# Moving weight splits, weight loads and small inverses inside the gated delta rule stage

## The chip, the cores and the metric

The program runs on one core of a Trainium2 chip. The metric is the device time of one execution in microseconds (us). Three executions of the kernel before took 2763.74, 2757.8 and 2757.72 us; the median is 2757.8 us. The engines are named as the profile names them: PE is TensorE (matrix products), ACT is ScalarE, DVE is VectorE, POOL is GpSimd, SP is SyncE, whose instructions here only start DMA transfers.

## The reference

The whole program is a stack of mixers and feed-forward layers over 528 tokens (16 meta tokens and 512). The stage that the change touches is the recurrence of the first mixer, a gated delta rule with 16 value heads and 8 query and key heads of width 128. Cut to what matters:

```python
def chunk_gated_delta_rule(q, k, v, g, beta):
    '''S_t = a_t (I - b_t k_t k_t^T) S_{t-1} + b_t k_t v_t^T, o_t = S_t^T q_t (S: dk x dv).'''
    cum = jnp.cumsum(g, axis=-1)
    decay = jnp.exp(jnp.where(causal, cum[..., :, None] - cum[..., None, :], -jnp.inf))
    k_beta = k * beta[..., None]
    a = jnp.where(strict, jnp.einsum('bhnid,bhnjd->bhnij', k_beta, k) * decay, 0.0)
    rhs = jnp.concatenate([v * beta[..., None], k_beta * jnp.exp(cum)[..., None]], axis=-1)
    sol = lax.linalg.triangular_solve(a + eye, rhs, left_side=True, lower=True, unit_diagonal=True)
    u, w = sol[..., :dv], sol[..., dv:]
    attn = jnp.einsum('bhnid,bhnjd->bhnij', q, k) * decay
    def step(state, xs):
        v_new = u_c - jnp.einsum('bhck,bhkv->bhcv', w_c, state)
        o = jnp.einsum('bhck,bhkv->bhcv', q_c, state) + jnp.einsum('bhij,bhjv->bhiv', attn_c, v_new)
        state = state * last_c[..., None, None] + jnp.einsum('bhck,bhcv->bhkv', k_c, v_new)
...
    o = rms_norm(o, w_norm) * jax.nn.silu(z.reshape(b, t, GDN_V_HEADS, GDN_HEAD_DIM).astype(jnp.float32))
```

Beside the recurrence the layer needs z, a projection of the normed input by 2048 columns of weights, which is used only after the recurrence.

## The kernel before

**Weights.** All projection weights come in half blocks of 256 columns, 1,024 KB each. SP loads a half block into raw (`next_load`, `load`). ACT copies it, rounded, into whi (`act_split`, L305), and DVE writes the difference into wlo (`dve_split`, L312). PE multiplies by both halves in three terms (`pe_hb`, L289). whi and wlo have two slots. In this stage raw has one slot only, since the other holds tiles of the recurrence, so a half block can be loaded only when the one before it has been split by DVE: `next_load(n)` has SP wait for that on the semaphore w_lo. Half blocks are numbered from HB_GDN_OUT below as +0, +1 and so on.

**Halves.** The 528 tokens are cut into five chunks of 106. For each chunk the 16 heads are worked in two turns of eight, a half. So there are ten halves, t = 0 to 9, one after another, because the state g_S goes from chunk to chunk. Two groups of four heads (x = 0, 1) follow each other inside a half. The z projection is laid between: two of its eight half blocks are multiplied ahead of half 0 and one in each of the halves 0 to 5 (z = t + 2, `z_block`). Halves 6 to 9 have no z block.

**A half on PE** (`half` in `pe_gdn`): transposes of v (L903) and of k (L911), k times state (L916, which waits for ACT's copy g_VT of the transposed v), the z block (L289), then three merges (l = 0, 1, 2), each with a transpose of g_U (L939; not in the first), a product by g_AT (L948) and a product (L958); then the solution (L965), products for the next halves (L880, L890), the output (L977, L978) and the state's increment (L981). The first merge's L958 also waits for the z output, since it writes the same bank.

**A half on DVE** (`half` in `dve_gdn`), in the order of the code: g_KD; g_EC times q, which waits for the transfer of the decay rows (L1131); the residual (L1117); the split of half block t + 3; z output (L1111) with the small inverse in between; then for every merge the copy of PE's product into g_U (L1145, L1147), with the last inverse after the first of them; g_TV; the matrices g_AT of half t + 2; the new state (L1161) with g_AN of the next half (L1057). In the halves without z block the small inverse stands behind the copies of the first merge, and the last inverse behind those of the second.

**The inverse of the next half.** The triangular matrices are inverted in 16 x 16 blocks. For the half t + 1, SP writes g_AT out to memory (`blocks_out`, L1252), reads it back with the blocks side by side into g_X (`blocks_in`, L1256), DVE inverts them (`small_inverses`, from L1064, and `last_inverses`, ending in L1104), SP brings them back (`blocks_back`, L1262 and L1266), and POOL spreads them over g_U and g_TV (`expand`, L1186). `small_inverses` waits for the g_X transfer. `cum_rows` (L1242) brings g_D for a later half and `decay_rows` (L1245) g_EC for the next one, issued once the output of the half is done.

**Order.** Nothing here is ordered by a scheduler. Each engine runs its instructions in the order in which the code issues them, and waits at semaphores. That holds for SP too: a DMA behind a waiting one is not issued. All the transfers named above go through SP's one queue.

Of the kernel before, what the change touches and what calls it, by code (L numbers as in the profile page):

```python
# [25 lines left out]
HALVES = 2 * NCH  # L26
# [22 lines left out]
N_Z = 8  # L49
# [66 lines left out]
def build_program(nc, A, out):  # L116
    with ExitStack() as ctx:
# [875 lines left out]
        def act_gdn(act):  # L993
# [6 lines left out]
            def half(t):  # L1000
# [3 lines left out]
                if t == 0:  # L1004
                    act_split(act, HalfBlock(HB_GDN_OUT + 3))
# [21 lines left out]
            decays(1)  # L1027
            for t in range(HALVES):
                half(t)

        def dve_gdn(dve):
# [89 lines left out]
            def half(t):  # L1121
# [13 lines left out]
                if t + 3 < N_Z + 2:  # L1135
                    dve_split(dve, HalfBlock(HB_GDN_OUT + t + 3))
                if z < N_Z:
                    z_out(z, 0)
                    small_inverses(t + 1)
                    z_out(z, 1)  # L1140
                for l in range(MERGES):
# [7 lines left out]
                    if more and l == 0 and z >= N_Z:  # L1149
                        small_inverses(t + 1)  # L1150
                    if more and l == (0 if z < N_Z else 1):
                        last_inverses(t + 1)
# [5 lines left out]
                for x, g in groups_of(t):  # L1158
# [4 lines left out]
                    if more:  # L1163
                        decayed(t + 1, x)

# [11 lines left out]
            for x in range(2):  # L1177
                decayed(0, x)
            for t in range(HALVES):
                half(t)  # L1180
# [42 lines left out]
        def sp_gdn(sp, load):  # L1223
# [29 lines left out]

            def blocks_in(t):
                sp.wait_ge(S("g_dX"), 16 * (5 * t + 2))
                sp.dma_start(g_X[0:X_ROWS, 0:BLK * BLK].rearrange("p (r c) -> p r c", c=BLK), blocks_a).then_inc(S("g_dX"), 16)  # L1256
                if t < HALVES - 1:
                    cum_rows(t + 1)
# [25 lines left out]
            blocks_in(0)  # L1284
# [6 lines left out]
            blocks_out(1)  # L1291
            for t in range(HALVES):
                z = t + Z_EARLY
                if t < HALVES - 1:
                    blocks_in(t + 1)
                if t + 3 < N_Z + 2:
                    next_load(HB_GDN_OUT + t + 4)
# [5 lines left out]
                if z >= N_Z:  # L1303
                    n = 2 * (z - N_Z)
                    sp.wait_ge(S("z_out"), 16 * 2 * N_Z)
                    sp.dma_start(z_a[:, n:n + 2, :], scr_z[n:n + 2].rearrange("n p t -> p n t")).then_inc(S("z_in"), 16)
                if t < HALVES - 2:
                    blocks_out(t + 2)
                if t < HALVES - 1:
                    sp.wait_ge(S("g_o"), nth(t, 1))  # L1310
                    decay_rows(t + 1)
            sp.wait_ge(S("z_in"), 16 * 4)
# [13 lines left out]
        def act_gdn_z(act):  # L1326

            for t in range(2 * N_Z):
                act.wait_ge(S("z_in"), 16 * (4 if t < N_Z else 6))
# [16 lines left out]
        def dve_gdn_out(dve):  # L1346
# [19 lines left out]
            dve.wait_ge(S("z_in"), 16 * 6)  # L1366
# [1222 lines left out]
```

## Time and profile before

| what | value |
|---|---|
| median of three executions | 2757.8 us |
| the profiled execution, its own time | 2763.74 us |
| its span, first to last instruction | 2761.9 us |
| PE, DVE, ACT, POOL busy | 2573.1, 1450.2, 795.2, 254.2 us |
| PE's share of the chain that ended last | 84% |
| DVE's share of it | 9% |
| mean granted PE clock | 0.930 |

The page counts an engine as busy while an instruction of it runs. The chain that ended last is followed back from the end of the execution: at each step to what released the instruction. A group of instructions is one line of the code on one engine; its row gives busy time, the mean of one instruction in ns, and the idle time ahead of them with what ended most of it. The granted clock is a share of full speed, at which PE runs at 2.4 GHz. In the timeline a bracket at the end of a row gives the idle time ahead of it and what released it; a row without one did not wait.

### The profile page before, as it was taken

The numbers are of one execution on the slowest core, as the hardware profiler recorded it, in microseconds if no ns is written. First come the engines' busy times: TensorE is split into PE (matmuls) and PEld (weight loads), VectorE is DVE, ScalarE is ACT, GpSimd is POOL, SyncE is SP. The second block draws the span as 40 slices with busy tenths as digits, with TensorE's granted clock in tenths as the row PEclk, the third lists the DMA queues.
The fourth block names the chain that finished last, engine by engine and source line by source line (L and its number), as shares of the span: only waits on it lengthen the run. The fifth ranks groups of instructions, "written<-read, shape, count | busy, mean of one in ns | idle before, by whom it ended". The sixth has DMA issues, their size and how long they took to land.

```text
span 2761.9 us, 39882 instructions
## 1 busy us (share of the span) xinstructions
PE 2573.1 (93%) x16152; PEld 2256.9 (82%) x16152; DVE 1450.2 (53%) x1964; ACT 795.2 (29%) x1031; POOL 254.2 (9%) x206
## 2 busy tenths in 40 slices
PE   6998999888999999989997999998996788899998
PEld 6997999878999999989886888886884445688886
DVE  6676677762553443542464666667216364434433
ACT  5322222224231221331222322222223353323322
POOL 1000233320010000100100100002003100100001
PEclk9997999895999999999886999998997899899999
DMA  3222433332122222222101345543220000122221
GB/s 126 80 88 66 104 82 85 84 68 79 62 79 93 89 91 91 91 93 77 46 0 45 119 164 177 171 156 113 99 91 16 0 0 15 61 94 102 93 92 61
DMA packets 91969, 230.90 MB, mean 84 GB/s; under 512 B 59994, under 2 KB 61612, under 8 KB 67668
## 3 DMA queue, kind: packets, MB, share of 16 engines
q1 hardware_dynamic: 86320, 197.04, 22.3%
q10 hardware_dynamic: 5540, 32.30, 3.4%
q8 instruction: 82, 1.34, 0.2%
q14 instruction: 27, 0.22, 0.0%
HBM read 217.67 MB, written 11.64 MB: 83 GB/s over the span
## 4 chain that ended last, share of the span: by engine, by line
PE 84%; DVE 9%; ACT 3%; issue 2%; DMA 1%; DVEq 0%; ACTq 0%; POOL 0%; POOLq 0%; SPq 0%
PE ps L289 64%; PE ps L453 2%; PE ps L479 1%; PE ps L965 1%; PE ps L293 1%; PE ps L2160 1%; PE ps L948 1%; PE ps L958 1%; PE ps L2142 1%; DVE g_tmp L1092 1%; PE ps L1609 1%; DMA g_EC<-scr_g 1%; PE ps L1610 1%; DVE a_mx L2226 1%; PE ps L978 1%
## 5 line engine op out<-in xcount | busy, mean ns | idle before, releaser
L289 PE MATMUL ps<-xa_hi,whi 128*128 128x264 f32 (+1 forms) x2512 | 656.1, 320 | 42.5 <-DVE wlo L312 19.8
L289 PE MATMUL ps<-xa_lo,whi 128*128 128x264 f32 (+1 forms) x2512 | 651.6, 319 | 0.0
L289 PE MATMUL ps<-xa_hi,wlo 128*128 128x264 f32 (+1 forms) x2512 | 649.5, 318 | 0.0
L312 DVE TENSOR_TENSOR wlo<-raw,whi 128x2048 fp32r<-128x2048 f32 x161 | 369.9, 2298 | 256.6 <-ACT whi L305 256.6
L289 PEld LDWEIGHTS ps<-xa_hi,whi 128*128 128x128 f32 x2512 | 419.2, 191 | 85.1 <-issue 33.1
L305 ACT ACTIVATE whi<-raw 128x2048 fp32r<-128x2048 f32 x161 | 307.5, 1910 | 586.4 <-PE ps L289 580.7
L289 PEld LDWEIGHTS ps<-xa_lo,whi 128*128 128x128 f32 x2512 | 418.8, 191 | 29.8
L289 PEld LDWEIGHTS ps<-xa_hi,wlo 128*128 128x128 f32 x2512 | 418.0, 191 | 30.1
L289 PE MATMUL ps<-xb_hi,whi 128*128 128x264 f32 (+1 forms) x1280 | 385.2, 341 | 7.4 <-DVE xb_lo L1726 5.6
L289 PE MATMUL ps<-xb_lo,whi 128*128 128x264 f32 (+1 forms) x1280 | 386.1, 342 | 0.0
L289 PE MATMUL ps<-xb_hi,wlo 128*128 128x264 f32 (+1 forms) x1280 | 384.3, 341 | 0.0
L289 PEld LDWEIGHTS ps<-xb_hi,whi 128*128 128x128 f32 x1280 | 220.9, 189 | 42.5 <-DVE xb_lo L1726 7.4
L289 PEld LDWEIGHTS ps<-xb_hi,wlo 128*128 128x128 f32 x1280 | 221.0, 189 | 27.7
L289 PEld LDWEIGHTS ps<-xb_lo,whi 128*128 128x128 f32 x1280 | 220.8, 189 | 27.7
L364 POOL TENSOR_TENSOR n_sq<-n_sq 128x512 f32<-128x512 f32 (+1 forms) x42 | 78.7, 1875 | 1404.6 <-ACT n_sq L374 1402.5
L647 DVE TENSOR_TENSOR h<-ps,h 128x528 f32<-128x528 f32 (+1 forms) x88 | 61.4, 697 | 189.3 <-PE ps L289 189.3
L584 ACT ACTIVATE xb_hi<-m_y 128x512 fp32r<-128x512 f32 (+1 forms) x96 | 61.1, 637 | 304.6 <-DVE m_y L624 280.4
L627 DVE TENSOR_TENSOR xb_lo<-m_y,xb_hi 128x512 fp32r<-128x512 f32 (+1 forms) x96 | 67.0, 698 | 67.5 <-ACT xb_hi L584 67.5
L649 DVE SCALAR_TENSOR_TENSOR h<-ps,b_mod,h 128x512 f32<-128x512 f32 x40 | 30.0, 750 | 123.3 <-PE ps L289 123.3
L758 DVE SCALAR_TENSOR_TENSOR conv_acc<-conv_in,par,conv_acc 128x528 f32<-128x528 f32 x96 | 73.8, 769 | 11.3 <-DVE conv_acc L755 0.2
L621 DVE SCALAR_TENSOR_TENSOR m_act<-ps,rstd 128x528 f32<-128x528 f32 (+1 forms) x64 | 44.5, 696 | 50.1 <-PE ps L289 48.4
L1017 ACT ACTIVATE g_B<-ps 106x424 f32<-106x424 f32 (+1 forms) x60 | 28.6, 477 | 104.0 <-PE ps L948 103.1
(387 smaller groups left out, 2977.3 us busy)
## 6 DMA issues: line engine op xcount, KB each, us to landing
raw<-weights SPq DMA_DIRECT2D x161, 1024.0 KB, 4.9
mod_w<-weights_mod ACTq DMA_DIRECT2D x24, 1024.0 KB, 4.9
g_EC<-scr_g SPq DMA_DIRECT2D x10, 424.0 KB, 5.2
scr_z<-z_st SPq DMA_DIRECT2D x16, 264.0 KB, 4.2
g_D<-scr_g SPq DMA_DIRECT2D x10, 371.0 KB, 5.8
scr_a<-g_AT SPq DMA_DIRECT2D x10, 318.0 KB
h<-x_in ACTq DMA_DIRECT2D x4, 528.0 KB, 8.2
z_a<-scr_z SPq DMA_DIRECT2D x4, 528.0 KB, 4.6
```

Of the source, the lines that this page charges most:

```text
L289: mm = pe.matmul(ps[:, at_ + step * c + bank, 0:tn], w[:, hb.slot, k, c * P:(c + 1) * P], x[:, k, t0:t0 + tn], start=(k == 0 and n == 0), ...
L305: act.activation(whi[:, hb.slot], raw[:, hb.raw_slot], ACT.Copy).then_inc(S("w_hi"), 1)
L312: dve.tensor_tensor(wlo[:, hb.slot], raw[:, hb.raw_slot], whi[:, hb.slot].bitcast(F32), ALU.subtract).then_inc(S("w_lo"), 1)
L364: pool.tensor_tensor(flat(sq[:, 0], pieces), flat(sq[:, 0], pieces), flat(sq[:, k], pieces), ALU.add)\
L453: mm = pe.matmul(ps[0:size, 4, bass.ds(i * (2 * heads) + (j * n * heads + first * heads), heads)], sq[:, buf, t:t + size], ones[:, 0:1] if ...
L584: act.activation(flat(xb_hi[:, t], pieces), flat(m_y[:, c], pieces), ACT.Copy).then_inc(S("two_hi"), 1)
L621: dve.scalar_tensor_tensor(cols(m_act[:, c], pieces), pair(c, pieces), 0.0, cols(rstd, pieces), ALU.max, ALU.mult)\
L627: dve.tensor_tensor(flat(xb_lo[:, t], pieces), flat(m_y[:, c], pieces), flat(xb_hi[:, t], pieces).bitcast(F32), ALU.subtract).then_inc(S(" ...
L647: ins = dve.tensor_tensor(x, pair(c, pieces), x, ALU.add)
L649: ins = dve.scalar_tensor_tensor(x, pair(c, pieces), scale(2 * j + c), x, ALU.mult, ALU.add)
L758: ins = dve.scalar_tensor_tensor(conv_acc[:, c, :], x, w, conv_acc[:, c, :], ALU.mult, ALU.add)
L1017: act.activation(g_B1[rows, 4 * x:4 * x + 4, 0:n], ps[rows, 4 * x, 0:4 * CH].rearrange("p (a t) -> p a t", a=4)[:, :, 0:n], ACT.Copy).then ...
```

## The change

The change moves instructions of the stage; it computes the same values.

- ACT splits half block +3 ahead of half 0 instead of behind the g_VT copies of half 0.
- DVE splits half block +3 at the end of its prologue, and half block t + 4 at the very end of half t (t = 0 to 5), instead of half block t + 3 behind the residual of half t.
- `small_inverses(t + 1)` stands straight behind the residual in every half, ahead of both z outputs and of the first g_U copies. `last_inverses(t + 1)` stands behind the first merge's copies in every half.
- SP: `blocks_in` is merged into `blocks_out`, and `cum_rows` stands between the two transfers of it. `blocks_out(t + 1)` is issued at the start of half t, behind `decay_rows(t)` and `next_load`, instead of at the end of half t - 1 ahead of `decay_rows(t)`. `next_load` of half block t + 5 stands at the end of half t.
- z_a is read back in one transfer in half 6 instead of four in halves 6 to 9, and the counts of the semaphore z_in follow.

```diff
@@ act_gdn
-                if t == 0:
-                    act_split(act, HalfBlock(HB_GDN_OUT + 3))
...
             decays(1)
+            act_split(act, HalfBlock(HB_GDN_OUT + 3))
             for t in range(HALVES):
                 half(t)
@@ dve_gdn
                 for x, g in groups_of(t):
                     residual(t, x, g)
-                if t + 3 < N_Z + 2:
-                    dve_split(dve, HalfBlock(HB_GDN_OUT + t + 3))
+                if more:
+                    small_inverses(t + 1)
                 if z < N_Z:
                     z_out(z, 0)
-                    small_inverses(t + 1)
                     z_out(z, 1)
...
-                    if more and l == 0 and z >= N_Z:
-                        small_inverses(t + 1)
-                    if more and l == (0 if z < N_Z else 1):
+                    if more and l == 0:
                         last_inverses(t + 1)
...
                     if more:
                         decayed(t + 1, x)
+                if z < N_Z:
+                    dve_split(dve, HalfBlock(HB_GDN_OUT + z + 2))
...
             for x in range(2):
                 decayed(0, x)
+            dve_split(dve, HalfBlock(HB_GDN_OUT + 3))
@@ sp_gdn
                     sp.dma_start(rows_a[s, :, 0:CH], g_AT[t % 2][s, :, :]).then_inc(S("g_dX"), 16)
-
-            def blocks_in(t):
+                if t < HALVES - 1:
+                    cum_rows(t + 1)
                 sp.wait_ge(S("g_dX"), 16 * (5 * t + 2))
                 sp.dma_start(g_X[0:X_ROWS, 0:BLK * BLK].rearrange("p (r c) -> p r c", c=BLK), blocks_a).then_inc(S("g_dX"), 16)
-                if t < HALVES - 1:
-                    cum_rows(t + 1)
...
             next_load(HB_GDN_OUT + 3)
             z_store(1, 1)
-            blocks_out(1)
+            next_load(HB_GDN_OUT + 4)
             for t in range(HALVES):
                 z = t + Z_EARLY
                 if t < HALVES - 1:
-                    blocks_in(t + 1)
-                if t + 3 < N_Z + 2:
-                    next_load(HB_GDN_OUT + t + 4)
+                    blocks_out(t + 1)
                 if z < N_Z:
                     z_store(z, 0)
                     z_store(z, 1)
                 if t < HALVES - 1:
                     blocks_back(t + 1)
-                if z >= N_Z:
-                    n = 2 * (z - N_Z)
-                    sp.wait_ge(S("z_out"), 16 * 2 * N_Z)
-                    sp.dma_start(z_a[:, n:n + 2, :], scr_z[n:n + 2].rearrange("n p t -> p n t")).then_inc(S("z_in"), 16)
-                if t < HALVES - 2:
-                    blocks_out(t + 2)
-                if t < HALVES - 1:
                     sp.wait_ge(S("g_o"), nth(t, 1))
                     decay_rows(t + 1)
+                if z < N_Z:
+                    next_load(HB_GDN_OUT + z + 3)
+                if z == N_Z:
+                    sp.wait_ge(S("z_out"), 16 * 2 * N_Z)
+                    sp.dma_start(z_a[:, :, :], scr_z[0:N_Z].rearrange("n p t -> p n t")).then_inc(S("z_in"), 16)
```

Below is what stands in a row on two engines, before and now. First SP around the start of a z half, before: raw is the load of a half block, scr_a and g_X are blocks_out and blocks_in, g_D and g_EC the rows for the decays, z_st the z outputs, scr_b and g_blk blocks_back.

```order
L1252 DMA scr_a<-g_AT_94 96x8x106
L1252 DMA scr_a<-g_AT_94 10x8x106
L1245 DMA g_EC<-scr_g 128x8x106
L1256 DMA g_X<-scr_a 56x16x16
L1242 DMA g_D_102<-scr_g 112x8x106
L2272 DMA raw<-weights 128x2048
L1237 DMA scr_z<-z_st_103 128x528
```

The same place now:

```order
L1244 DMA g_EC<-scr_g 128x8x106
L2263 DMA raw<-weights 128x2048
L1251 DMA scr_a<-g_AT_94 96x8x106
L1251 DMA scr_a<-g_AT_94 10x8x106
L1241 DMA g_D_102<-scr_g 112x8x106
L1255 DMA g_X<-scr_a 56x16x16
L1236 DMA scr_z<-z_st_103 128x528
```

The load has moved from behind g_X to ahead of scr_a, g_EC ahead of both, and g_D ahead of g_X.

Then SP between halves 6 and 7, now, where the one z_a transfer stands:

```order
L1244 DMA g_EC<-scr_g 128x8x106
L1303 DMA z_a<-scr_z 128x8x528
L1251 DMA scr_a<-g_AT_94 96x8x106
L1251 DMA scr_a<-g_AT_94 10x8x106
L1241 DMA g_D_102<-scr_g 112x8x106
L1255 DMA g_X<-scr_a 56x16x16
```

DVE in half 8, the last with an inverse to make and without z block. Before, from the residual to the copies of the second merge (the 56-row instructions up to 56x4x4 are the small inverse):

```order
L1117 SCALAR_TENSOR_TENSOR g_VT<-ps,g_tok,g_VT 106x128 x8
L1145 COPY_PREDICATED g_U<-g_maskU,ps 106x4x106 x2
L1064 COPY g_X<-ones 56x16
L1072 TENSOR_TENSOR g_tmp<-g_X 56x8
L1075 TENSOR_TENSOR g_X<-g_X,g_tmp 56x4x2
L1072 TENSOR_TENSOR g_tmp<-g_X 56x8
L1075 TENSOR_TENSOR g_X<-g_X,g_tmp 56x4x2
L1092 TENSOR_TENSOR g_tmp<-g_X 56x64 x2
L1096 TENSOR_REDUCE g_P_91<-g_tmp 56x16 x2
L1092 TENSOR_TENSOR g_tmp<-g_X,g_P_91 56x64 x2
L1096 TENSOR_REDUCE g_X<-g_tmp 56x4x4 x2
L1145 COPY_PREDICATED g_U<-g_maskU,ps 106x4x106 x2
```

Now:

```order
L1116 SCALAR_TENSOR_TENSOR g_VT<-ps,g_tok,g_VT 106x128 x8
L1063 COPY g_X<-ones 56x16
L1071 TENSOR_TENSOR g_tmp<-g_X 56x8
L1074 TENSOR_TENSOR g_X<-g_X,g_tmp 56x4x2
L1071 TENSOR_TENSOR g_tmp<-g_X 56x8
L1074 TENSOR_TENSOR g_X<-g_X,g_tmp 56x4x2
L1091 TENSOR_TENSOR g_tmp<-g_X 56x64 x2
L1095 TENSOR_REDUCE g_P_91<-g_tmp 56x16 x2
L1091 TENSOR_TENSOR g_tmp<-g_X,g_P_91 56x64 x2
L1095 TENSOR_REDUCE g_X<-g_tmp 56x4x4 x2
L1143 COPY_PREDICATED g_U<-g_maskU,ps 106x4x106 x2
L1091 TENSOR_TENSOR g_tmp<-g_X 56x512
```

The first merge's copies now stand behind the small inverse, and the last inverse (from 56x512) follows them directly.

## Rows read from the trace of the kernel before

**Rows 1.** the page: chain by line; the group of the VectorE splits
```profile
PE ps L289 64%; PE ps L453 2%; PE ps L479 1%; PE ps L965 1%; PE ps L293 1%; PE ps L2160 1%; PE ps L948 1%; PE ps L958 1%; PE ps L2142 1%; DVE g_tmp L1092 1%; PE ps L1609 1%; DMA g_EC<-scr_g 1%; PE ps L1610 1%; DVE a_mx L2226 1%; PE ps L978 
...
L312 DVE TENSOR_TENSOR wlo<-raw,whi 128x2048 fp32r<-128x2048 f32 x161 | 369.9, 2298 | 256.6 <-ACT whi L305 256.6
```

**Rows 2.** stretches: length, busy us (count) by engine, clock, DMA; halves 3, 7
```profile
412.62:449.49 36.87, 35.96 (x319) 34.58 (x318) 25.51 (x51) 9.61 (x18) 12.09 (x9) 0.95 0.36 85
553.09:583.28 30.19, 25.86 (x222) 24.41 (x222) 20.83 (x46) 7.70 (x16) 10.22 (x8) 0.89 0.37 76
```

**Rows 3.** chain of waits: start us, length us, what; halves 0 and 4
```profile
303.47 1.81 PE ps L916 x16
...
318.51 1.62 PE ps L958 x16
...
464.45 1.62 PE ps L958 x16
...
470.60 1.08 DVE g_U L1145 x2
...
474.37 1.96 PE ps L965 x16
```

**Rows 4.** chain of waits, halves 6 and 7
```profile
529.12 2.60 DVE wlo L312
531.72 0.56 DVE g_U L1145
...
553.09 5.81 DMA g_EC<-scr_g
...
562.11 0.56 DVE g_U L1145
...
568.82 0.63 DVE g_U L1145
...
573.67 3.16 PE ps L965 x16
```

**Rows 5.** timeline of VectorE, small inverse of half 3, both ends
```profile
422.02 0.25 DVE L1064 COPY g_X<-ones 56x16 f32<-56x16 f32 x1
...
425.64 0.33 DVE L1096 TENSOR_REDUCE g_X<-g_tmp 56x16 f32<-56x64 f32 x2
```

**Rows 6.** timeline of ScalarE, start of half 0
```profile
302.63 1.09 ACT L1003 ACTIVATE g_VT<-ps 106x512 f32<-106x512 f32 x2 [10.06 <-PE ps L903]
308.18 1.92 ACT L305 ACTIVATE whi<-raw 128x2048 fp32r<-128x2048 f32 x1 [4.46 <-DMA raw<-weights]
```

**Rows 7.** prologue: SP queue, VectorE; then DMA issues (KB, us to landing)
```profile
300.38 0.43 SPq L2272 DMA_DIRECT2D raw<-weights  x1
...
304.07 0.84 SPq L1252 DMA_DIRECT2D scr_a<-g_AT  x2
310.37 0.31 SPq L1256 DMA_DIRECT2D g_X<-scr_a  x1
...
313.48 0.17 DVE L1064 COPY g_X<-ones 56x16 f32<-56x16 f32 x1 [0.45 <-DMA g_X<-scr_a]
...
315.45 0.33 DVE L1096 TENSOR_REDUCE g_X<-g_tmp 56x16 f32<-56x64 f32 x2
...
raw<-weights SPq DMA_DIRECT2D x1, 1024.0 KB, 5.4
...
z_b<-scr_z SPq DMA_DIRECT2D x1, 2112.0 KB, 9.3
```

**Rows 8.** timeline of the SyncE queue ahead of half 4
```profile
445.15 0.82 SPq L1252 DMA_DIRECT2D scr_a<-g_AT  x2
...
448.60 0.31 SPq L1256 DMA_DIRECT2D g_X<-scr_a  x1
```

**Rows 9.** timeline of GpSimd, expansions ahead of halves 4 and 6
```profile
448.16 2.09 POOL L1186 TENSOR_TENSOR g_TV<-g_blk,g_diag 106x896 f32<-106x896 f32 x1
...
521.82 2.10 POOL L1186 TENSOR_TENSOR g_TV<-g_blk,g_diag 106x896 f32<-106x896 f32 x1
```

More of the change, by code:

```diff
@@ L1283, in sp_gdn @@
             blocks_out(0)
-            blocks_in(0)
             z_store(0, 0)
@@ L1302, in sp_gdn @@
                     blocks_back(t + 1)
-                if z >= N_Z:
-                    n = 2 * (z - N_Z)
-                    sp.wait_ge(S("z_out"), 16 * 2 * N_Z)
-                    sp.dma_start(z_a[:, n:n + 2, :], scr_z[n:n + 2].rearrange("n p t -> p n t")).then_inc(S("z_in"), 16)
-                if t < HALVES - 2:
-                    blocks_out(t + 2)
-                if t < HALVES - 1:
                     sp.wait_ge(S("g_o"), nth(t, 1))
                     decay_rows(t + 1)
-            sp.wait_ge(S("z_in"), 16 * 4)
+                if z < N_Z:
[3 more added lines that the diff above has]
+                    sp.dma_start(z_a[:, :, :], scr_z[0:N_Z].rearrange("n p t -> p n t")).then_inc(S("z_in"), 16)
             for name in ENGINES:
@@ L1328, in act_gdn_z @@
             for t in range(2 * N_Z):
-                act.wait_ge(S("z_in"), 16 * (4 if t < N_Z else 6))
+                act.wait_ge(S("z_in"), 16 if t < N_Z else 48)
                 z = z_a[:, t, :] if t < N_Z else z_b[:, t - N_Z, :]
@@ L1365, in dve_gdn_out @@
             low(KT - 1)
-            dve.wait_ge(S("z_in"), 16 * 6)
+            dve.wait_ge(S("z_in"), 48)
             for j in range(4):
```

## The prediction

> **What bounds the kernel now.** I read the page's chain of waits first. TensorE's L289 projections hold 64% of it [rows 1], but most of them lie outside the edited stage, the gated delta rule from 272 us to 641 us. So I read its ten halves one by one.
>
> A half that still has a z block (halves 0 to 5) is a TensorE chain almost throughout: the z block, the first merge's two products, the second of them (L958) at 464.45 in half 4. TensorE is busy 35.96 of 36.87 us in half 3 [rows 2, 3]. VectorE, with 25.51 us busy, has room. Of its steps only the last inverse and its copies stand in the chain, and the change leaves those where they are in such a half.
>
> The halves without a z block (6 to 9) have another bound. Half 7 takes 30.19 us with TensorE busy 25.86 [rows 2]. Its chain begins with the g_EC transfer (553.09, 5.81 us), goes through VectorE's residual to the first g_U copy at 562.11, and then through the merges, with VectorE's last inverse between 569.45 and L965 at 573.67 [rows 4].
>
> So two things decide: what newly stands ahead of the first g_U copy on VectorE, and whether the g_X transfer, for which small_inverses waits, still comes ahead of need. It does now: in half 3 the small inverse starts at 422.02 and its row names no wait [rows 5].
>
> **Part 1: ACT's early split in half 0.** The split of half block +3 moves ahead of the g_VT copies. Its load was issued at 300.38 and ACT could split from 308.18 on, 7.8 us later; the copies ran from 302.63, before it, 0.54 us each [rows 6, 7]. Now they wait behind it: 308.18 + 1.92 = 310.10, first copy done at 310.64. TensorE's L916 waits for that copy and the whole z block is queued behind L916, which started at 303.47 [rows 3]. That is +7.2 us, and nothing hides it, since every later TensorE instruction of the half stands behind.
>
> **Part 2: the queue that SP works off.** next_load now stands ahead of blocks_out, and it waits for the VectorE split that ends a half; g_D moves ahead of g_X too. Before half 4, blocks_out was issued at 445.15 and g_X at 448.60, 3.45 us behind it [rows 8]. Now the load waits for the split. I let the split start when GpSimd's expansion, which also reads SBUF, is over: 448.16 + 2.09 = 450.25 [rows 9]; if it need not wait for that it starts 0.7 us earlier. It takes 2.30 [rows 1], so the load goes at 452.6.
>
> Then g_X comes in three steps. The load lands 5.4 us after its issue, the usual figure in this stage [rows 7]. Blocks_out is through 2.2 us behind a load: in the prologue the load landed at 308.18 and g_X, which waits for blocks_out, was issued at 310.37, though blocks_out had gone at 304.07 (6.3 us, not 3.45) [rows 6, 7]. g_X itself took 3.1 us (310.37, VectorE released at 313.48) [rows 7]. Together 10.7 us. Bounds: if blocks_out does not suffer from the load, 0.4 + 3.45 + 3.1 = 7.0; if the load takes the prologue's 7.8 and g_D ahead adds about 1, 14.1. I take 10.7: the prologue is the one place where blocks_out follows a load at all.
>
> The Trainium skill ("DMA: Bandwidth & Descriptors", section "Two DMAs through the same engine are not ordered") says that descriptors of one queue start in order on a DMA engine but are pipelined, and that nothing orders transfers across the 16 engines. By its first half g_X is as late as computed; by its second it could come after 7.0 us, which is the overlap rival below. The 6.3 us of the prologue lean to the first half.
>
> **z halves 1 to 5.** g_X lands at 452.6 + 10.7 = 463.3. small_inverses takes 3.95 us (422.02 to 425.97) [rows 5] and now comes ahead of both z outputs, the first of which takes 0.65. So 467.9, against L958 at 464.45, which waits for that output: +3.45 us a half, 17.3 for five. Bounds: 0 (g_X by 459.8) and +6.9. The split itself costs nothing: it fills VectorE's wait for g_EC. If it outlasts that wait, the residual comes later by at most its 2.3 us, and the z block of TensorE covers that.
>
> **Half 0.** The split ends at 310.10 + 2.30 = 312.4, load 312.45, g_X 323.15, small inverse and z output to 327.75. L958 stood at 318.51 [rows 3], moved by part 1 to 325.7, so +2.05 more: 9.25 together. Bounds 7.2 and 12.7.
>
> **Half 6.** Before, the split stood between residual and g_U (529.12, 2.60 us) and the copy came at 531.72 [rows 4]. Now it starts when the expansion ends, 521.82 + 2.10 = 523.92 [rows 9], and ends at 526.2; the load goes at 526.3, g_X lands at 537.0, and with no z block between, the small inverse stands bare ahead of g_U: 540.95, +9.2. Given back: the last inverse now runs beside the second merge. From the second-merge copy to L965 it was 573.67 - 569.45 = 4.2 us, against 474.37 - 471.68 = 2.7 in a half where that order already holds [rows 3, 4], so -1.5. Net +7.7. With g_X in time: -2.6 for the split, +2.3 for a small inverse without GpSimd beside it (313.48 to 315.78) [rows 7], -1.5, so -1.8. The upper bound is +11.1.
>
> **Half 7.** z_a is now one transfer of 2,112 KB right behind g_EC and ahead of blocks_out; z_b, as large, took 9.3 us [rows 7]. 553.5 + 9.3 + 2.2 + 3.1 = 568.1, small inverse to 572.05, against 562.11: +9.95 - 1.5 = +8.45. With g_X in time +0.8 (2.3 - 1.5).
>
> **Half 8.** Only g_EC stands ahead of blocks_out, no load, so g_X comes in time and the small inverse is bare: +0.8. Half 9 has no next half and stays.
>
> **Sum.** 9.25 + 17.3 + 7.7 + 8.45 + 0.8 = 43.5 us. The profiled execution took 2763.74 us (span 2761.9), so 2807.2 on it. It lies 5.9 us above the median of 2757.8; the terms are waits and do not scale with that, so I forecast 2757.8 + 43.5 = 2801.3, say 2801.
>
> **Rivals.**
> First, the waits cost TensorE its clock as well. For: half 3, with little idle time, has a granted clock of 0.95, and half 7, with 4.3 us of it, 0.89 [rows 2]; the same sixteen L965 take 1.96 us in half 4 and 3.16 in half 7 [rows 3, 4], so part of them ran at 1.2 and not at 2.4 GHz. Half 3's missing 0.05 is 1.8 of its 36.87 us. If each of the nine touched halves loses that much more, it is +16: 2817. Against: some of these waits will be short. The Trainium skill ("TensorE: Matmul & The Clock Gate", Part 1) says that a gate lowers TensorE's clock by how busy it has lately been, which speaks for this rival.
> Second, the transfers overlap. Then g_X is never late, and what stays is part 1 and the bare inverses: 7.2 - 1.8 + 0.8 + 0.8 = 7.0, or 2765. Against: the 6.3 us.
> Third, faster. The place is the raw tile of block +3. If it is there when ACT has finished its prologue, part 1 costs nothing, and with overlap as well the sum is 7.0 - 7.2 = -0.2; with g_X so early the z outputs never hold TensorE, and if three of the z halves regain the 1.8 us of clock it is -5.6; the small inverse covered in halves 7 and 8 too, by another 4.6, ends at -10.2, or 2748. It decides from the tile landing by 302, 6 us sooner than it did. Against: its load still goes only when block +2 is split, and landed at 308.18 [rows 6, 7].
>
> **Chances.** The forecast (g_X late, clock nearly kept) 0.66; the clock rival 0.19; overlap 0.12; faster 0.03. The forecast's own range is 2785 to 2820. For 8 in 10 I take 2776 to 2822: the low end keeps the cases where g_X is late by half as much, the high end the cheaper part of the clock rival. About 0.3%, 8.3 us, is what a measurement of this kernel can tell from no change; the overlap case lies partly within it, so slower 0.90, within 0.07, faster 0.03.
>
> **What would show it.** Right: g_VT copies near 310.1 behind a split on ACT; in the prologue and in halves 1 to 6 VectorE's small inverse waiting for the g_X transfer, and L958 coming late behind it; halves 1 to 5 near 40 us each, half 7 near 38.6. Wrong: g_X issued some 4 us behind blocks_out although the load is ahead of it, or a small inverse without a wait. Each z half where that holds takes 3.45 us from the sum, halves 6 and 7 some 8 to 9 each. If the granted clock of the z halves falls to 0.9, the first rival has come on top.

## The result: slower by 1.6%, and the profile after

The changed kernel took 2803.95 us (median of four executions, 2797.1 to 2812.22), the kernel before 2758.12 us beside it. The ratio is 1.0163, 95% interval 1.0132 to 1.0194. The forecast was 2801 us. The profiled execution has a span of 2807.7 us against 2761.9, so 45.8 us more.

On the page, the two lines that answer to [rows 1], the chain by line and the VectorE splits:

```profile
PE ps L289 60%; DMA scr_a<-g_AT 2%; PE ps L453 2%; PE ps L479 1%; PE ps L958 1%; DVE wlo L312 1%; PE ps L965 1%; PE ps L293 1%; PE ps L2151 1%; PE ps L948 1%; PE ps L2133 1%; PE ps L1600 1%; PE ps L1601 1%; DMA g_X<-scr_a 1%; DVE a_mx L2217 1%
...
L312 DVE TENSOR_TENSOR wlo<-raw,whi 128x2048 fp32r<-128x2048 f32 x161 | 373.6, 2320 | 261.6 <-ACT whi L305 261.6
```

The projections have fallen from 64% of the chain to 60%; blocks_out (scr_a) is in it with 2% and g_X with 1%. The splits are as long as before (2320 ns for 2298).

All of the growth lies in the stage. Its ten halves, from one g_EC issue to the next (the last ends with the z_b issue), took 368.48 us before and take 415.20 now; what follows is 2120.8 us in both. The stretches of after, first the whole stage, then halves 1, 3, 6, 7 and 8, answer to [rows 2]: length, busy us (count) of PE, PEld, DVE, ACT and POOL, granted clock, DMA share, GB/s.

```profile
271.70:686.90 415.20, 354.11 (x2968) 339.55 (x2968) 252.39 (x484) 93.60 (x169) 98.93 (x80) 0.88 0.31 71
345.97:387.43 41.46, 37.44 (x318) 35.99 (x318) 27.12 (x49) 9.59 (x17) 9.89 (x8) 0.92 0.32 74
425.89:466.56 40.67, 37.02 (x318) 35.72 (x318) 26.95 (x49) 9.59 (x17) 9.90 (x8) 0.92 0.31 76
550.45:588.31 37.86, 25.04 (x222) 23.57 (x222) 24.84 (x47) 7.68 (x16) 9.89 (x8) 0.82 0.32 67
588.31:626.16 37.85, 24.55 (x222) 23.27 (x222) 22.48 (x46) 7.68 (x16) 9.90 (x8) 0.82 0.38 97
626.16:658.72 32.56, 27.89 (x214) 26.38 (x214) 16.96 (x42) 6.79 (x14) 6.21 (x4) 0.79 0.19 34
```

The same stretch of the whole stage before:

```profile
272.62:641.10 368.48, 343.70 (x2968) 329.38 (x2968) 244.93 (x484) 93.86 (x169) 111.95 (x80) 0.93 0.34 80
```

Read both as length less PE's busy time. The same 2968 matmuls are busy for 354.11 us instead of 343.70: 10.4 us, at a clock of 0.88 instead of 0.93. The other 36.3 us are new idle time of PE (61.1 instead of 24.8). This split is the tool for all that follows, because the length of a half also moves with the clock, while its idle time repeats better: between after and the kernel that has only ACT's early split put back, halves 1 to 9 differ by up to 4.5 us in length and by at most 0.6 us in idle time. In us, from the same view:

| half | 0 | 1 | 2 | 3 | 4 | 5 | 6 | 7 | 8 | 9 | sum |
|---|---|---|---|---|---|---|---|---|---|---|---|
| length, before | 65.5 | 36.9 | 35.2 | 36.9 | 35.2 | 38.5 | 32.3 | 30.2 | 27.7 | 30.2 | 368.5 |
| length, after | 74.3 | 41.5 | 38.5 | 40.7 | 40.3 | 43.6 | 37.9 | 37.9 | 32.6 | 28.2 | 415.2 |
| idle, before | 2.4 | 0.9 | 0.9 | 0.9 | 0.9 | 0.9 | 6.2 | 4.3 | 3.8 | 3.5 | 24.8 |
| idle, after | 9.4 | 4.0 | 2.9 | 3.7 | 2.9 | 4.5 | 12.8 | 13.3 | 4.7 | 3.0 | 61.1 |
| forecast of the growth | 9.25 | 3.45 | 3.45 | 3.45 | 3.45 | 3.45 | 7.7 | 8.45 | 0.8 | 0 | 43.5 |
| idle grew by | 7.0 | 3.1 | 2.0 | 2.7 | 2.0 | 3.6 | 6.6 | 9.0 | 0.9 | -0.5 | 36.3 |

Of the 10.4 us of busy time, 1.7 lie in half 0, 8.5 in halves 1 to 5 and 0.2 in halves 6 to 9 together, although those four have 15.9 us of the new idle time. So the second price, in the clock, was paid in the z halves.

What PE and DVE wait for in the stage, from the list of waits of after (engine and line, releaser: us in total, times, longest):

```profile
DVE g_X L1063 <- DMA g_X<-scr_a: 46.3, 9, 5.9
...
PE ps L939 <- DVE g_U L1143: 33.1, 15, 13.0
...
PE ps L958 <- DVE z_st L1110: 15.5, 5, 3.7
...
PE ps L916 <- ACT g_VT L1003: 7.5, 1, 7.5
```

The small inverse waits for g_X in all nine halves that have one; in before it waited once in the stage, for 0.45 us [rows 7]. Behind it PE waits for z_st five times (halves 1 to 5) and for the first g_U copies in halves 6 to 8.

One z half in full, half 1 of after, by the chain of waits (start us, length us, what):

```profile
346.02 1.06 POOL g_S L1215
347.17 0.69 DVE g_S L1157
347.86 0.51 DVE g_AN L1056
348.37 2.90 DVE wlo L312
351.28 0.35 SPq L2263
351.73 0.38 SPq L1251
352.15 6.89 DMA scr_a<-g_AT
359.06 2.12 DMA g_X<-scr_a
361.20 0.71 DVE g_X L1063
361.93 0.81 DVE g_tmp L1071
362.77 0.95 DVE g_X L1074
363.74 0.93 DVE g_tmp L1071
...
366.18 0.63 DVE z_st L1110
366.94 2.60 PE ps L958 x16
```

g_EC went at 345.97. The split ends at 351.27, the load goes at once (351.28), blocks_out behind it (351.73), g_X at 359.06. The small inverse runs from 361.20 to 366.1, and PE's L958 comes after a wait of 3.61 us. Its 16 products then take 2.60 us, where they took 1.62 [rows 3]: the clock has fallen in the wait.

### The profile page after: what moved, and what is told of

The parts are those of the page before. It is cut to its first block, busy times and chain, and to the rows that moved or that the text cites. A ratio compares the mean times of both kernels' runs of the same rounds, so it can differ in the third digit from the quotient of the medians.

```text
span 2807.7 us, 39879 instructions
## 1 busy us (share of the span) xinstructions
PE 2582.4 (92%) x16152; PEld 2266.7 (81%) x16152; DVE 1457.9 (52%) x1964; ACT 794.9 (28%) x1031; POOL 241.2 (9%) x206
## 4 chain that ended last, share of the span: by engine, by line
PE 79%; DVE 11%; DMA 4%; ACT 3%; issue 2%; SPq 0%; DVEq 0%; POOL 0%; ACTq 0%; POOLq 0%
PE ps L289 60%; DMA scr_a<-g_AT 2%; PE ps L453 2%; PE ps L479 1%; PE ps L958 1%; DVE wlo L312 1%; PE ps L965 1%; PE ps L293 1%; PE ps L2151 1%; PE ps L948 1%; PE ps L2133 1%; PE ps L1600 1%; PE ps L1601 1%; DMA g_X<-scr_a 1%; DVE a_mx L2217 1%
## 5 line engine op out<-in xcount | busy, mean ns | idle before, releaser
L312 DVE TENSOR_TENSOR wlo<-raw,whi 128x2048 fp32r<-128x2048 f32 x161 | 373.6, 2320 | 261.6 <-ACT whi L305 261.6
L584 ACT ACTIVATE xb_hi<-m_y 128x512 fp32r<-128x512 f32 (+1 forms) x96 | 61.1, 637 | 304.5 <-DVE m_y L624 280.3
L758 DVE SCALAR_TENSOR_TENSOR conv_acc<-conv_in,par,conv_acc 128x528 f32<-128x528 f32 x96 | 73.9, 769 | 11.3 <-DVE conv_acc L755 0.2
L958 PE MATMUL ps<-g_U,g_B 106*106 106x106 f32 (+1 forms) x480 | 54.1, 275 | 15.6 <-DVE z_st L1110 15.5
## 6 DMA issues: line engine op xcount, KB each, us to landing
z_a<-scr_z SPq DMA_DIRECT2D x1, 2112.0 KB, 11.3
```

What stands on the lines that cost most here:

```text
L312: dve.tensor_tensor(wlo[:, hb.slot], raw[:, hb.raw_slot], whi[:, hb.slot].bitcast(F32), ALU.subtract).then_inc(S("w_lo"), 1)
L584: act.activation(flat(xb_hi[:, t], pieces), flat(m_y[:, c], pieces), ACT.Copy).then_inc(S("two_hi"), 1)
L758: ins = dve.scalar_tensor_tensor(conv_acc[:, c, :], x, w, conv_acc[:, c, :], ALU.mult, ALU.add)
L958: mm = pe.matmul(ps[first, 4 * x + 2, q * CH:q * CH + m], g_B1[second, 4 * x + q, first], g_U[second, 4 * x + q, second], start=True, stop ...
```

## The experiments

Each kernel was timed beside the kernel before on the same chip, on four chips in all (median of before there 2760.1, 2760.1, 2760.4 and 2762.1 us); ratios are to that.

### Undoing the change part by part

**ACT's early split back where it was (from after).**

```diff
 (ACT, half t, behind the g_VT copies)
+                if t == 0:
+                    act_split(act, HalfBlock(HB_GDN_OUT + 3))
 (ACT, ahead of half 0)
-            act_split(act, HalfBlock(HB_GDN_OUT + 3))
```

> The changed kernel, with ScalarE's split of half block +3 back behind the g_VT copies of half 0. Queue theory (the load ahead of blocks_out makes g_X late, and every wait in half 0 ends at g_X): TensorE's z block of half 0 starts 7.2 us earlier, but L958 still waits for the z output behind the small inverse, so half 0 stays within 1 us of its 74.3 us and the time within 2 us of 2804. Stall theory (the 7.2 us at ScalarE are the cost of half 0): half 0 falls to 67 us and the time to 2797.

Measured: 2806.26 us, ratio 1.0159 (1.0136 to 1.0183), as slow as after. The wait at L916 is gone and its like stands at L958 (timeline of PE, in brackets the idle time ahead and what ended it):

```profile
326.00 3.18 PE L958 MATMUL ps<-g_U,g_B 106*106 106x106 f32 x16 [8.48 <-DVE z_st L1111]
```

Half 0 has 9.3 us idle instead of 9.4. The edit and SP's new order are two waits beside each other, and half 0 pays the longer one.

**ACT's early split alone (from before).** The edit is Part 1 of the prediction and nothing else.

> The kernel before, with ScalarE's early split for half 3 moved ahead of the g_VT copy of half 0, and nothing else of the change. Part 1 priced alone: the g_VT copy stands behind the landing of half 3's piece, TensorE waits about 7 us for it at L916, and blocks_out, g_X and the small inverse of half 0 are early enough to cover nothing of it: half 0 goes from 65.5 to about 72.7 us, halves 1 to 9 stay, the time is about 2765 to 2767 us (ratio 1.0026). Rival: the move costs nothing here either, since the wait at L958 shrinks by what the wait at L916 grows; half 0 stays at 65 to 67 us and the time at 2758 to 2760 us.

Measured: 2769.51 us, ratio 1.0034 (1.0018 to 1.005), +9.1 us. Half 0 went from 65.5 to 72.2 us; its idle time grew by 4.8, the rest is clock. (In the profiled execution the other halves ran at a better clock than in before, so that its stage is only 1.7 us longer; the medians of many executions carry the verdict.)

```profile
308.97 3.54 PE L916 MATMUL ps<-g_S,qkv 128*106 128x128 f32 x16 [4.87 <-ACT g_VT L1003]
```

The wait is the one that Part 1 names, and it is a price only while nothing later in half 0 is later still. Its size hangs on the landing: here ACT could start 5.5 us after the load's issue (301.01, 306.53), in after 8.2 us (298.54, 306.73), in before 7.8 [rows 6, 7].

**The load behind g_X (from after).**

```diff
             z_store(1, 1)
-            next_load(HB_GDN_OUT + 4)
             for t in range(HALVES):
...
                     blocks_out(t + 1)
+                if z <= N_Z:
+                    next_load(HB_GDN_OUT + z + 2)
...
-                if z < N_Z:
-                    next_load(HB_GDN_OUT + z + 3)
```

> The changed kernel, with next_load moved behind blocks_out and g_X in SP's order (half block t+4 at the start of half t); the one z_a transfer stays ahead of blocks_out of half 7. Queue theory: halves 1 to 5 return to 35.2 to 37.5 us each (together 22 us less than the changed kernel), half 0 keeps the 7.2 us of ScalarE's split and loses about 1.5, half 6 comes down by 6 to 32, half 7 stays near 38 because z_a is still ahead; time about 2774. Order theory (the small inverse ahead of the z outputs and of g_U, and not the queue, is the cost): halves 1 to 5 stay near 40 us and the time within 5 us of 2804.

Measured: 2776.45 us, ratio 1.0054 (1.0031 to 1.0077). Halves 1 to 5 have 0.9 us idle each, as before, and half 6 has 7.7 instead of 12.8. Half 0 keeps its 9.5. In half 7 z_a still stands ahead of blocks_out (idle 13.7). This one edit gives back 27 of the 46 us, as the queue theory had it.

**The same, with ACT's split back and z_a moved behind the last g_EC.**

```diff
+                if t == 0:
+                    act_split(act, HalfBlock(HB_GDN_OUT + 3))
...
-            act_split(act, HalfBlock(HB_GDN_OUT + 3))
...
-                if z == N_Z:
+                if t == HALVES - 2:
                     sp.wait_ge(S("z_out"), 16 * 2 * N_Z)
                     sp.dma_start(z_a[:, :, :], ...)
+            sp.wait_ge(S("z_in"), 16)
```

> As the run with the loads moved behind, and in addition ScalarE's split of block +3 back in half 0 and the z_a transfer moved to behind g_EC of half 9, where no blocks_out follows. What is left of the change is VectorE's order. Queue theory: half 0 back to 65.5 to 66 us, half 7 to 31, half 8 near 28.5; time 2757 to 2762. Order theory: half 7 and 8 stay at 36 or more; time above 2785. Clock theory (half of the loss is the clock and comes with any bare small inverse): halves 6 to 8 stay 2 us or more above the kernel before each, time 2764 to 2770.

Measured: 2773.39 us, ratio 1.0045 (1.0031 to 1.0059). Now that g_X comes early, ACT's edit is what half 0 pays: idle 3.3 instead of 9.5. Half 7 has 6.9 instead of 13.7. But halves 6 to 9 still have 23.5 us idle against 17.8 before. VectorE in half 7 of this kernel:

```profile
559.06 2.15 DVE L1117 SCALAR_TENSOR_TENSOR g_VT<-ps,g_tok,g_VT 106x128 f32<-106x128 f32 x8
562.22 0.28 DVE L1064 COPY g_X<-ones 56x16 f32<-56x16 f32 x1 [1.01 <-DMA g_X<-scr_a]
562.53 0.91 DVE L1072 TENSOR_TENSOR g_tmp<-g_X 56x8 f32<-56x8 f32 x1
563.48 0.93 DVE L1075 TENSOR_TENSOR g_X<-g_X,g_tmp 56x8 f32<-56x8 f32 x1
564.45 0.16 DVE L1072 TENSOR_TENSOR g_tmp<-g_X 56x8 f32<-56x8 f32 x1
...
566.05 1.14 DVE L1144 COPY_PREDICATED g_U<-g_maskU,ps 106x424 f32<-106x424 uint32 x2
```

Between residual and g_U copies stand 1.0 us of waiting and 3.8 of small inverse. PE's L939 waits 6.55 us for the copy. With no load at all ahead of blocks_out, g_X comes just late. The time lies in none of the three expected ranges: half 8 came back to 28.9 us, as the queue theory had it, but half 7 stayed at 35.6, as the order theory had it. And the time fell by 3 us only, where the idle time fell by 11.3: PE's busy time in the profiled stage rose from 340.7 to 347.0 us.

**And VectorE's order in the late halves as before.** From the kernel just told:

```diff
-                if more:
-                    small_inverses(t + 1)
                 if z < N_Z:
+                    small_inverses(t + 1)
                     z_out(z, 0)
...
-                    if more and l == 0:
+                    if more and l == 0 and z >= N_Z:
+                        small_inverses(t + 1)
+                    if more and l == (0 if z < N_Z else 1):
                         last_inverses(t + 1)
```

> The run with loads, ScalarE's split and z_a moved back, and in addition VectorE's order of the halves 6 to 9 as before: small inverse behind the first merge's g_U copies, last inverse behind the second's. What is left are the z halves' order, the splits at the end of a half, and blocks_out behind g_EC. If the bare small inverse behind a g_X that is only just in time is what half 7 (35.6 us) pays: half 7 falls to 30 to 31, TensorE idles 2 to 3 us there instead of 6.5, half 6 to 29.5 to 31 since its split stays away, time 2757 to 2763. If it is g_EC, slowed by blocks_out behind it: half 7 stays above 33, time above 2768.

Measured: 2756.8 us, ratio 0.9989 (0.9978 to 1.0), no difference from before. Idle in halves 6 to 9: 4.2, 3.9, 3.5, 3.9. This is the first theory of the expectation, a bare small inverse behind a g_X that is only just in time, though half 7 keeps 3.9 us idle and not 2 to 3. With this the account of the idle time closes: in the stage it goes 61.1 (after), 42.6 (load behind), 31.3 (ACT, z_a), 23.2 (late order), and was 24.8 in the kernel before. The time went 2804, 2776, 2773, 2757: it ends where the idle time does, but single steps of it also carry the clock, and are no price list.

### What makes g_X late

It can be the wait for the split, or the transfer that stands ahead. Three kernels tell them apart.

**The load on ScalarE's queue, at the same moment (from after).** SP still waits for the split, ACT issues the load, 0.01 us behind blocks_out's issue.

```diff
-                    next_load(HB_GDN_OUT + z + 3)
+                    sp.wait_ge(S("w_lo"), HB_GDN_OUT + z + 3)
 (ACT, half t, behind the g_VT copies)
+                if t + Z_EARLY <= N_Z:
+                    act.wait_ge(S("w_lo"), HB_GDN_OUT + t + 4)
+                    act_load(act, HB_GDN_OUT + t + 4)
```

> The changed kernel with the same load at the same moment, but started by ScalarE on its own DMA queue (behind its g_VT copies, after the same wait for the split); SP waits for that split too and then issues blocks_out. Queue order theory (blocks_out stands behind the load in SP's queue): blocks_out is through 3.5 to 4.5 us after its issue instead of 6.9, the small inverses of halves 1 to 5 end before the z block does, these halves return to 35 to 37.5 us, time about 2783. Shared engines theory (the two transfers split the same 16 DMA engines, whatever the queue): blocks_out takes 5.5 us or more and halves 1 to 5 stay at 38.5 us or more, time 2795 to 2806.

Measured: 2804.58 us, ratio 1.0173 (1.0151 to 1.0195), as after. From blocks_out's issue to g_X's it is 7.1 us on average over halves 1 to 5, against 7.3 in after and 3.6 in before. It is the shared engines theory, and its range: the place in SP's queue is not what delays blocks_out.

**Half the bytes (from after).**

```diff
-                load(n)
+                load(n, half=n >= HB_GDN_OUT + 4)
```

> The kernel after, where the loads of halves +4 to +10 bring only half their bytes (the other half of the data is left out, so the output is not the reference's). If the bytes that stand ahead of blocks_out on the shared DMA engines delay it, blocks_out is through some 5 to 5.5 us after its issue in halves 1 to 5 instead of 6.9, each of these halves is about 1.5 us shorter than in the kernel after, and the time is about 2794 to 2797 us. Rival: it is a fixed price of any transfer issued just ahead (its latency, or its place in SP's queue), then blocks_out still takes 6.9 us, the halves stay at 38.5 to 43.6 us and the time is that of the kernel after, 2801 to 2806 us.

Measured: 2804.22 us, ratio 1.0145 (1.0121 to 1.0168). The load lands in 4.6 us instead of 5.4, and from blocks_out's issue to g_X's it is 6.6 us instead of 7.3. So bytes count, but half of them take away 0.7 us and not 3.7. PE's idle time in the z halves fell by 1.9 us together, and the clock (0.84 in half 2) took that back. Neither side of the expectation is met in full.

**The wait kept, the load behind g_X (from after).**

```diff
-                    next_load(HB_GDN_OUT + z + 3)
+                    sp.wait_ge(S("w_lo"), HB_GDN_OUT + z + 3)
...
                     blocks_out(t + 1)
+                if z <= N_Z:
+                    next_load(HB_GDN_OUT + z + 2)
```

> The kernel after, where SP still waits for the VectorE split at the end of a half, as before, but issues the load only behind g_X, so that no load stands ahead of blocks_out. Separates the wait from the transfer. Theory: the transfer ahead costs blocks_out about 3.8 us (7.3 from its issue to g_X's against 3.5 in the kernel before), and the z halves are late by 2 to 3.6 us of idle time, so without the transfer g_X is in time there: blocks_out is through 3.5 us after its issue, halves 1 to 5 go back to 35 to 37 us each, the time is about 2780 us; half 0 and half 7 stay as in the kernel after. Rival: what blocks_out pays is not the load (g_EC in flight, or g_D behind it); then it still takes 6 to 7.3 us, the z halves stay at 38 to 42 us and the time is 2800 to 2806 us; then the wait for the split alone, 5.3 us after g_EC, is what the stage pays.

Measured: 2793.01 us, ratio 1.0097 (1.0066 to 1.0127), between both. Half 1 by the chain:

```profile
347.61 2.91 DVE wlo L312
350.54 0.30 SPq L1251
350.89 3.49 DMA scr_a<-g_AT
354.40 5.31 DMA g_X<-scr_a
359.74 0.70 DVE g_X L1063
```

Blocks_out is through in 3.9 us, near the 3.5 of the theory. But g_X, only 56 KB, takes 5.31 us instead of 2.12. Over the five z halves it took 2.6 to 5.5. The delay has moved from the first transfer to the second. Two large transfers are near it. The load goes 0.35 us behind g_X. And g_D (371 KB) was issued some 3.0 us ahead of it and lands 2.4 to 4.2 us after g_X's issue.

The kernel with the load behind g_X and no wait has the same load as close behind. Its half 1 (g_D, g_X and the load on SP, then the small inverse on VectorE):

```profile
348.97 0.30 SPq L1241 DMA_DIRECT2D g_D<-scr_g  x1
353.89 0.31 SPq L1255 DMA_DIRECT2D g_X<-scr_a  x1
354.25 0.50 SPq L2262 DMA_DIRECT2D raw<-weights  x1
...
356.04 0.24 DVE L1063 COPY g_X<-ones 56x16 f32<-56x16 f32 x1
```

The small inverse, which needs g_X, starts 2.15 us behind g_X's issue without a wait, and 2.2 to 2.3 us behind it in halves 2 to 5. There g_D went 4.9 to 5.1 us ahead and had only 0.5 to 2.1 us left. So a load right behind does not delay g_X by itself. What differs is how long g_D is still in flight; whether it delays g_X alone or only together with the load, no run separates.

Set side by side, from g_EC's issue to g_X's in the z halves: 1.6 us before, 13.1 after, 9.2 with the wait and no load ahead, 7.4 with neither. In that last kernel blocks_out still takes 6.9 us, since it goes 0.5 us behind g_EC (424 KB), and that delays it as much as a load does. So the wait for the split is 5.3 of the 13.1, and blocks_out costs 3.6 to 3.9 us on average with nothing large just ahead and about 7 with the load or g_EC ahead of it. With the wait kept, the z halves have 1.4 to 2.8 us idle (1.4 in half 3, where g_X took 2.6 us); with it removed as well, 0.9.

### Does a waiting TensorE lose its clock

**Sixteen products without use in the wait (from after).** In halves 1 to 5 PE computes 16 products of the identity ahead of the first merge's L958.

```diff
+                        if l == 0 and x == 0 and 0 < t and z < N_Z:
+                            for _ in range(16):
+                                pe.matmul(ps[0:CH, 0, 0:CH], ident[0:CH, 0:CH], ident[0:CH, 0:CH], start=True, stop=True)
```

> The changed kernel with sixteen extra 106x106 matmuls in each of the halves 1 to 5, placed where TensorE waits 3.6 us for the z output ahead of the first merge's L958 (3.3 us of work at full clock; their results are thrown away). Clock theory (the idle time itself lowers TensorE's clock, and that is some 2 us of each such half): granted clock of halves 1 to 5 from 0.88-0.96 to 0.95 or more, L958 and L939 behind the wait back to full speed, each half 1 to 2 us shorter, time about 2797. Rival (the wait alone is the cost): halves the same or up to 1 us longer, time 2804 to 2809.

Measured: 2810.65 us, ratio 1.0179 (1.0162 to 1.0197). In the profiled execution the stage is 9.5 us shorter (405.7), the z halves 197.0 instead of 204.5 us, their clocks 0.96 to 1.00 instead of 0.88 to 0.96, and L958 takes 1.71 us instead of 2.60. So there the lost clock is a consequence of the wait, not of something else in the change. The time did not follow: two new waits, 8.9 us together, stand in a later stage that no edit touches. The list of waits, 1000 to 1140 us:

```profile
PE ps L289 <- DVE wlo L312: 8.9, 2, 4.6
```

What brings them is open. As a whole this kernel shows no gain.

### A version that beats both

The experiments say that an early g_X and a late, covered small inverse are worth more than early splits. What else stands bare on VectorE's way to the first g_U copy is the g_EC product, whose result is needed only for the output. **From the kernel before, it moves behind the merges**, and half 6's split to the end of that half:

```diff
-                dve.wait_ge(S("g_ec"), 16 * (t + 1))
-                for x, g in groups_of(t):
-                    (g_EC times q)
                 for x, g in groups_of(t):
                     residual(t, x, g)
-                if t + 3 < N_Z + 2:
+                if z < N_Z:
                     dve_split(dve, HalfBlock(HB_GDN_OUT + t + 3))
...
+                dve.wait_ge(S("g_ec"), 16 * (t + 1))
+                for x, g in groups_of(t):
+                    (g_EC times q)
```

> The kernel before, with two moves on VectorE: the product of g_EC with q (and its wait for the g_EC transfer) stands behind the merges, ahead of g_TV, instead of ahead of the residual; the split that half 6 carries ahead of g_U stands at the end of half 6 (its load one half later). If the late halves are bound by g_EC as the chain says: halves 7, 8, 9 lose 1.5 to 2 us each and half 6 about 4, halves 1 to 5 nothing; time about 2748. Rival: TensorE's own L958 of the first merge and its lower clock bind as soon as g_EC is gone: 0 to 3 us less in all, 2755 to 2758.

Measured: 2752.07 us, ratio 0.9966 (0.9954 to 0.9978). The time lies between the theory (2748) and the rival (2755 to 2758). Half 6 has 2.0 us idle instead of 6.2, as expected; halves 8 and 9 have 1.7 less, half 7 only 0.4 less.

**On top of it, the last inverse is cut in two**, three of its four steps where it stood and the last, with the copy, behind the next merge's copies:

```diff
-            def last_inverses(t):
+            def last_inverses(t, part):
-                for step in range(4):
+                for step in (0, 1, 2) if part == 0 else (3,):
...
-                        last_inverses(t + 1)
+                        last_inverses(t + 1, 0)
+                    if more and l == (1 if z < N_Z else 2):
+                        last_inverses(t + 1, 1)
```

> The version with g_EC's product behind the merges, and in addition the last inverse cut in two on VectorE: its first three steps behind the g_U copies where it stood (2.8 us), its last reduce and the copy (1.05 us) behind the copies of the next merge. The chain shows the last inverse 0.8 us too long for TensorE's merge in a z half and 1.1 to 1.5 in halves 6 to 8: 0.8 x 6 + 1.2 x 3 = 8 us less, time about 2744. Rival: g_blk now lands later and GpSimd's expansion delays the state, so that the late halves gain nothing: 2747 to 2750.

Measured: 2741.07 us, ratio 0.9932 (0.9919 to 0.9945), some 19 us better than before and 63 better than after. Three us more came back than the 2744 expected. Every half loses idle time, the z halves going from 0.9 to 0.5 us, the stage from 24.8 to 11.8. Its row for the stage, in the columns of the first one above:

```profile
272.62:619.59 346.97, 335.14 (x2968) 320.75 (x2968) 237.41 (x484) 93.89 (x169) 100.75 (x80) 0.95 0.36 85
```

The clock of the stage is 0.95, the highest of the three such rows shown here.

## Why the prediction came out as it did

The total was 2.95 us off, but several terms were off by more and cancelled, so that it came so near is luck. That g_X comes late behind the load and z_a, and ACT's copies behind the split, is the mechanism that was forecast, and its signs were seen: copies behind the split on ACT, a wait for g_X in every half that makes an inverse, four of the five z halves within 1.6 us of 40 (half 5 took 43.6), half 7 at 37.9. The reason given for the late g_X was half wrong, and the step "clock nearly kept" failed. The sizes are these.

**Part 1.** L916 waited 7.5 us for g_VT where 7.2 was forecast, and the copies ran at 308.54 behind the split at 306.73. Alone, the edit costs 4.8 us of idle time. The forecast for half 0 (7.2, then +2.05) took the later of two waits. The 2.05 is not there (idle +7.0 in all): g_X was there at 321.08, where 323.15 had been worked out, and L958 starts at 326.36 without a wait. Undoing Part 1 alone changes nothing. The prediction's own numbers said so, as the end of the split is set by the raw tile and not by g_VT; "nothing hides it" holds only without Part 2.

**Part 2, the queue.** From g_EC to g_X the working gave 5.5 + 7.6 = 13.1 us, and 13.1 was measured. Of the 7.6 the reason was half wrong. It is not that SP's queue serves in order: the load on another queue, issued at the same moment, delays blocks_out as much. The Trainium skill ("DMA: Bandwidth & Descriptors", section "Issuing engines are not separate DMA queues") says that transfers of all issuing engines run on the same 16 DMA engines and interleave. The run with the load on ScalarE's queue agrees, with 7.1 us from blocks_out's issue to g_X's. The g_X transfer itself was mis-sized: 3.1 us was taken, 2.1 measured. The 3.1 is from the prologue [rows 7], where g_D and a load were issued right behind g_X; in after g_D goes ahead of it. That this is the reason was not tried by itself; a load 0.36 us behind g_X, in the kernel with the load moved behind, did not do the like (at most 2.3 us).

**z halves.** The small inverse was taken as 3.95 us and took 4.0 to 5.0 (4.5 on average). In halves 1, 3 and 5 three of its first steps take 0.8 to 0.95 us each instead of 0.16, in halves 2 and 4 two, as in the half that was read [rows 5]. That cancelled about half of the g_X term. PE's waits at L958 sum to 15.5 us for 17.3 forecast; 13.4 of it is net idle time.

**Half 6.** +6.6 of idle time for 7.7 forecast. g_X was there 15.4 us after g_EC's issue (550.45, 565.84), where 16.2 had been worked out.

**Half 7.** +9.0 for 8.45. With z_a in flight, blocks_out was through 13.1 us after g_EC's issue (588.31, 601.42), where 11.9 had been worked out; g_X then took 2.1 instead of 3.1. The chain of waits in half 7 of after:

```profile
588.74 0.58 SPq L1303
...
591.46 9.95 DMA scr_a<-g_AT
601.42 2.08 DMA g_X<-scr_a
...
608.49 1.66 PE ps L939 x8
```

**Half 8.** Idle +0.9 for 0.8. The reason "no load, so g_X in time" did not hold fully: g_X came 5.9 us behind blocks_out (626.64, 632.57), because g_EC is in flight, and VectorE waited 0.68 us for it. The half is 4.9 us longer all the same. Its clock is 0.79, and in the kernel with only ACT's split put back the same instructions ran at 0.94 in 28.1 us. Halves 8 and 9 together took 60.7 us in after, 57.6 there and 57.8 before, so what the change does to them is not more than about 3 us, and may be the 0.8.

**The rivals.** The clock rival is not excluded but present in part: 10.4 us of the stage's growth is the same matmuls taking longer, where the forecast had none and the rival 16. The size is not sharp. PE's busy time in the stage is 340.7 to 347.0 us in before and the four of its relatives whose z halves do not wait (ACT's split alone, load behind, ACT and z_a back, late order back), and 351.7 to 360.1 in the five kernels where they do. The sign that the prediction named, a clock of 0.9 in the z halves, was nearly met: 0.92 over the five, 0.88 in half 5. The forecast step "clock nearly kept" failed. It was masked by the terms of waiting, which were 7.2 us too high together (43.5 against 36.3). A forecast with the right sizes would have been 36.3 + 10.4 = 46.7. The overlap rival failed, since in no half did g_X come ahead of need, though its premise, that transfers do overlap, is true: it is by overlapping that they delay each other. Faster was never near.

## What to carry to other kernels

Ahead of a small transfer that somebody waits for, neither a wait nor a large transfer that is still in flight belongs, on this queue or another; look at the time from the event that frees the data to the landing. Of two waits side by side the longer one is paid: undoing one alone tells nothing of its price, so it needs a kernel in which the other is gone. And compare stretches by PE's idle time and busy time apart, since a new wait can be paid a second time in the clock.

## What the runs showed of the hardware

- Blocks_out (351 KB) was through 3.6 to 3.9 us after its issue with nothing large just ahead, 7.3 with a load of 1,024 KB issued 0.45 us ahead, 7.1 with that load issued at the same moment on ScalarE's queue, 6.6 with half of the load's bytes, and 6.9 when it went 0.5 us behind g_EC (424 KB).
- g_X (56 KB) took 2.1 us in after, at most 2.3 with a load issued 0.36 us behind it and g_D within 2.1 us of its landing, and 2.6 to 5.5 with such a load and g_D 2.4 to 4.2 us from its landing.
- PE's L958 took 2.60 us after a wait of 3.6 us, 1.71 with the wait filled by products without use, and 3.18 after one of 8.48 us.
- Tiny VectorE steps on 56 x 8 elements take 0.16 us or 0.8 to 0.95 us. In half 1 of after the long ones start between 361.93 and 363.74 and the first short one at 364.69. GpSimd was then at work on g_D until 364.64 (timeline of GpSimd). That it is the cause was not tried.

```profile
360.97 1.74 POOL L1194 TENSOR_TENSOR g_D<-g_D,g_tok 106x424 f32<-106x424 f32 x2 [11.86 <-DMA g_D<-scr_g]
362.67 1.97 POOL L1198 TENSOR_TENSOR g_D<-g_D,g_neg 106x424 f32<-106x424 f32 x2
```
